# Layer 0's attention units interleaved with parts of the value projection and of the output projection

**Trace summary.** The page is one execution under the profiler, slowest core; times in us unless marked ns, Lnnn a source line. Parts: engine busy times, 40 slices in busy tenths (PEclk is TensorE's granted clock), DMA queues, the critical chain, the costliest instruction groups (busy, mean ns, idle before and its releaser), DMA issues.

```text
span 1636.0 us, 19846 instructions
## 1 busy us (share of the span) xinstructions
PE 1549.9 (95%) x7414; PEld 1288.4 (79%) x7415; DVE 1173.3 (72%) x894; ACT 985.4 (60%) x838; POOL 106.7 (7%) x77
## 2 busy tenths in 40 slices
PE   7988999999787999999997999999999999999994
PEld 7867888887676887888886887888888888888883
DVE  4865554456855888444444788888888888888986
ACT  4474433435564776334333777777777777777775
POOL 2600000000001200000001000101001001001000
PEclk9999999999896999999999999999999999999997
DMA  9823555554323999555656899999999999999992
GB/s 329 289 78 123 200 191 184 194 191 155 104 78 117 334 367 375 183 184 181 203 182 202 287 374 369 373 370 370 385 374 371 375 374 369 383 377 367 377 372 93
DMA packets 222060, 441.93 MB, mean 270 GB/s; under 512 B 10785, under 2 KB 10945, under 8 KB 222000
## 3 DMA queue, kind: packets, MB, share of 16 engines
q1 hardware_dynamic: 214752, 428.44, 73.2%
q0 software_dynamic: 7248, 12.64, 2.6%
HBM read 443.15 MB, written 10.53 MB: 277 GB/s over the span
## 4 chain that ended last, share of the span: by engine, by line
PE 90%; DVE 5%; ACT 2%; issue 1%; DMA 1%; POOL 0%; ACTq 0%; SPq 0%; POOLq 0%; DVEq 0%
PE ps L1159 27%; PE ps L1161 27%; PE ps L1160 27%; PE ps L1500 1%; DVE w_lo L803 1%; PE ps L1341 1%; PE ps L1342 1%; PE ps L1343 1%; PE ps L1259 1%; PE ps L1296 1%; PE ps L1273 1%; DVE sc L922 1%; ACT w_hi L524 1%; DVE sc L906 1%; PE ps L1427 0%
## 5 line engine op out<-in xcount | busy, mean ns | idle before, releaser
L803 DVE TENSOR_TENSOR w_lo<-raw,w_hi 128x2048 fp32r<-128x2048 f32 x406 | 943.8, 2334 | 314.4 <-ACT w_hi L524 314.3
L524 ACT ACTIVATE w_hi<-raw 128x2048 fp32r<-128x2048 f32 x406 | 777.5, 1916 | 313.2 <-PE ps L1161 300.4
L1159 PE MATMUL ps<-w_hi,act_hi 128*128 128x512 f32 x1376 | 544.7, 396 | 22.0 <-issue 9.8
L1161 PE MATMUL ps<-w_hi,act_lo 128*128 128x512 f32 x1376 | 539.1, 392 | 0.0
L1160 PE MATMUL ps<-w_lo,act_hi 128*128 128x512 f32 x1376 | 538.8, 392 | 0.0
L1159 PEld LDWEIGHTS ps<-w_hi,act_hi 128*128 128x128 f32 x1376 | 260.4, 189 | 78.7 <-issue 18.5
L1161 PEld LDWEIGHTS ps<-w_hi,act_lo 128*128 128x128 f32 x1376 | 260.0, 189 | 55.2
L1160 PEld LDWEIGHTS ps<-w_lo,act_hi 128*128 128x128 f32 x1376 | 260.3, 189 | 52.6
L1159 PE MATMUL ps<-w_hi,hT_hi 128*128 128x512 f32 x616 | 242.4, 393 | 0.0
L1161 PE MATMUL ps<-w_hi,hT_lo 128*128 128x512 f32 x616 | 240.2, 390 | 0.0
L1160 PE MATMUL ps<-w_lo,hT_hi 128*128 128x512 f32 x616 | 239.8, 389 | 0.0
(11 more groups left out here) (167 smaller groups left out, 891.3 us busy)
## 6 DMA issues: line engine op xcount, KB each, us to landing
raw<-in_moe_w_gate SPq DMA_DIRECT2D x112, 1024.0 KB, 7.2
raw<-in_moe_w_up SPq DMA_DIRECT2D x112, 1024.0 KB, 7.3
raw<-in_moe_w_down SPq DMA_DIRECT2D x112, 1024.0 KB, 6.9
raw<-in_ffn_w_gate SPq DMA_DIRECT2D x14, 1024.0 KB, 5.0
raw<-in_ffn_w_up SPq DMA_DIRECT2D x14, 1024.0 KB, 5.0
raw<-in_ffn_w_down SPq DMA_DIRECT2D x14, 1024.0 KB, 4.8
raw<-in_na_w_qkv SPq DMA_DIRECT2D x12, 1024.0 KB, 13.9
raw<-in_gqa_w_qkv SPq DMA_DIRECT2D x6, 1024.0 KB, 4.9
```

The source lines that it names most:

```text
L524: act.activation(w_hi[:, n % SPLIT], raw[:, n % RAW], ACT.Copy).then_inc(hi_ready, 1)
L803: dve.tensor_tensor(w_lo[:, n % SPLIT], raw[:, n % RAW], w_hi[:, n % SPLIT].bitcast(F32), ALU.subtract).then_inc(lo_ready, 1)
L1159: pe.matmul(out, hi, wh, start=start, stop=False)
L1161: return pe.matmul(out, lo, wh, start=False, stop=stop)
```

**Starting point.**

| what | value |
|---|---|
| median of three runs | 1641.39 us (1638.74 to 1643.2) |
| profiled execution, its own time | 1637.88 us |
| profiled execution, span | 1636.0 us |
| TensorE / VectorE / ScalarE busy in the span | 95% / 72% / 60% |
| first scores of layer 0 to the last matmul of its output projection | 74.61 to 145.4 us |
| first matmul of the feed-forward part of layer 0 | 148.32 us |
| granted clock between 95 and 96 us | 0.50 (1.00 from 74 to 92 us and from 97 us on) |
| VectorE busy between 90 and 98 us | 7.85 of 8 us |

**Computes.**

```python
def neighborhood_attention(h, w_qkv, rpb, w_o):      # 16 heads of 64
    qkv = h @ w_qkv                                  # 1024 x 3072
    ...
    s = jnp.einsum('bqhd,biqjhd->bhqij', q_r, k_nb) + bias
    p = softmax(s)
    ...
    o = jnp.einsum('bhqij,biqjhd->bqhd', p, v_nb)
    return o @ w_o                                   # 1024 x 1024

a = rmsnorm(h, norm_g[i, 0])
a = neighborhood_attention(a, na_w_qkv[j], na_rpb[j], na_w_o[j])
h = h + rmsnorm(a, norm_g[i, 1])
f = rmsnorm(h, norm_g[i, 2])
f = swiglu(f, ffn_w_gate[j], ffn_w_up[j], ffn_w_down[j])
```

**Change tried.** The second half of the values is made in four parts, run at units 0 to 3 (one tile first, kept, then the other, both in bank 7). Three of the four parts that the output projection takes from the first eight heads run at units 6, 7 and 8, and the fourth behind the loop; the four parts of the last eight heads follow, tile by tile. For this the pieces of the output weights come rows first. The attention output uses bank 6 alone, so the values of a unit wait for the split of the unit before. The first half of the values moves to banks 2 and 3: it waits for three copies of q and k instead of four, and the first unit's second scores wait for its copy. ScalarE and VectorE split the output weights' pieces at other units (VectorE at units 1, 4 and 5 instead of 1, 2 and 3), and the norm behind it takes its tiles in the order that `norms(3)` has. Layer 1's attention keeps its order, apart from the single output bank.

```diff
--- before.py
+++ after.py
...
@@ -255,7 +256,7 @@
 
             a, t = u // 2, u % 2
             dst = acts[:, 2 * a:2 * a + 2, t * P:(t + 1) * P]
-            src = ps[:, 6 + u % 2, 0:2 * P].rearrange("p (b n) -> p b n", b=2)
+            src = ps[:, 6, 0:2 * P].rearrange("p (b n) -> p b n", b=2)
             if layer == 0:
                 return dst.rearrange("p b (r c) -> p b r c", c=GRID_W), rows_of(src)
             return dst, src
@@ -317,20 +318,22 @@
                     pieces += [(w_down, (s - 1) * COLS, half * COLS) for half in range(2)]
             return pieces
 
-        front = (columns_then_halves(na_w_qkv[0], range(0, 3 * D, COLS)) + columns_then_halves(na_w_o[0], (0, COLS))
+        front = (columns_then_halves(na_w_qkv[0], range(0, 3 * D, COLS))
+                 + [(na_w_o[0], half * PK * P, c0) for half in range(2) for c0 in (0, COLS)]
                  + swiglu_pieces(ffn_w_gate[0], ffn_w_up[0], ffn_w_down[0])
                  + columns_then_halves(gqa_w_qkv[0], qkv1_columns) + columns_then_halves(gqa_w_o[0], (0, COLS)))
         assert len(front) == J0 and FFN_PIECES % RAW == 0 and FFN_PIECES % SPLIT == 0
 
 
         PRODUCTS = {1: (O0, 0, F0), 3: (Q1 - 2, 4, Q1), 5: (O1, 0, J0)}
+        BY_TILE = 1, 3
         TURN_BANK = {0: 4, 2: 0, 4: 4, 6: 4}
 
 
         SUMS = {(0, 0, 0): 1, (0, 1, 0): 2, (7, 0, 0): 21, (7, 1, 0): 22}
         ROOTS = {(0, 0): 1, (0, 1): 2, (7, 0): 15, (7, 1): 16}
         for k in PRODUCTS:
-            first = [(k, 0, 0), (k, 0, 1), (k + 1, 0, 0), (k, 1, 0)] if k == 3 else [
+            first = [(k, 0, 0), (k, 0, 1), (k + 1, 0, 0), (k, 1, 0)] if k in BY_TILE else [
                 (k, 0, 0), (k, 1, 0), (k, 0, 1), (k + 1, 0, 0)]
             for i, key in enumerate(first + [(k, 1, 1), (k + 1, 1, 0)]):
                 SUMS[key] = 2 + 6 * (k // 2) + i + 1
@@ -341,16 +344,22 @@
 
             return 2 * (T * (k // 2) + t) + half + 1
 
+        def product_bank(k, t, j):
+
+            return 7 if (k, t, j) == (1, 0, 0) else PRODUCTS[k][1] + 2 * t + j
+
         def product_ready(k, t, j):
 
 
 
             n = PRODUCTS[k][0]
+            if k == 1:
+                return (first_output, j + 1) if t == 0 else (piece_used, n + 3 + j)
             if k == 3:
-                return (tile0_done, 2 + j) if t == 0 else (piece_used, n + 1 + j)
+                return (tile0_done, 1 + j) if t == 0 else (piece_used, n + 1 + j)
             if j == 0:
                 return piece_used, n + 2
-            return (tile0_done, 1 if k == 1 else 4) if t == 0 else (piece_used, n + 4)
+            return (tile0_done, 3) if t == 0 else (piece_used, n + 4)
 
         block = ctx.enter_context(nc.Block())
 
@@ -552,7 +561,7 @@
                 free_junk(k, t, j)
                 sig, count = product_ready(k, t, j)
                 act.wait_ge(sig, count)
-                act.activation(junk[:, 0:COLS], ps[:, PRODUCTS[k][1] + 2 * t + j, :], ACT.Square,
+                act.activation(junk[:, 0:COLS], ps[:, product_bank(k, t, j), :], ACT.Square,
                                accum_out=sumsq[:, t, j:j + 1]).then_inc(sumsq_ready, 1)
 
             def keep_turned(k, t):
@@ -568,17 +577,17 @@
 
                 after = PRODUCTS[k][2]
                 act.preload_act_table(ACT.Sqrt)
-                if k == 3:
+                if k in BY_TILE:
                     split_until(after + 1)
                 square_product(k, 0, 0)
-                if k != 3:
+                if k not in BY_TILE:
                     square_product(k, 1, 0)
                     split_until(after + 1)
                 square_product(k, 0, 1)
                 root(k, 0)
                 square_h(k + 1, 0)
                 root(k + 1, 0)
-                if k == 3:
+                if k in BY_TILE:
                     square_product(k, 1, 0)
                 square_product(k, 1, 1)
                 if k == 5:
@@ -606,13 +615,31 @@
                 act.wait_ge(nrm_ready, T * 3 + t + 1)
                 act.activation(tok_hi[:, t, :], nrm[:, t, :], ACT.Copy).then_inc(tok_hi_ready, 1)
 
-            def keep_values(half):
-
-                act.wait_ge(piece_used, Q0 + 10 + 2 * half)
-                act.activation(v0[:, :, half * COLS:(half + 1) * COLS], ps[:, 4 + 2 * half:6 + 2 * half, :], ACT.Copy
-                               ).then_inc(qkv_kept[0], 1)
-
-            def attention(i, following, beside=lambda: None):
+            def keep_first_values():
+
+                act.wait_ge(piece_used, Q0 + 10)
+                act.activation(v0[:, :, 0:COLS], ps[:, 2:4, :], ACT.Copy).then_inc(qkv_kept[0], 1)
+
+            def keep_second_values(t):
+
+                act.wait_ge(value_made if t == 0 else piece_used, 1 if t == 0 else O0)
+                act.activation(v0[:, t, COLS:], ps[:, 7, :], ACT.Copy).then_inc(values_kept, 1)
+
+            def beside_first(u):
+
+                if u == 0:
+                    split_until(O0 + 1)
+                if u == 3:
+                    keep_second_values(1)
+                    split_until(O0 + 2)
+                if u == 4:
+                    split_until(O0 + 3)
+
+            def beside_second(u):
+                if u < SPLIT:
+                    split_until(O1 + u + 1)
+
+            def attention(i, beside, before_turned=lambda u: None):
 
                 s = att[i]
                 units = 2 * HEADS // 4
@@ -632,8 +659,7 @@
                             last = act.activation(sc[:, u % 2, q, :], src, ACT.Exp, bias=nmax[:, u % 2, q:q + 1],
                                                   accum_out=psums[:, u % 2, q:q + 1])
                         last.then_inc(s["exp_ready"], 1)
-                    if u == 1:
-                        beside()
+                    before_turned(u)
                     if 1 <= u <= units:
                         act.wait_ge(s["probs_turned"], u)
                         if u >= 3:
@@ -641,8 +667,7 @@
                         act.activation(pT[:, (u - 1) % 2].rearrange("p a n -> p (a n)"),
                                        ps[:, 4:6, :].rearrange("p b n -> p (b n)"), ACT.Copy
                                        ).then_inc(s["pT_ready"], 1)
-                    if u < SPLIT:
-                        split_until(following + u + 1)
+                    beside(u)
 
             def swiglu_both_tiles(base, s_of, job=None):
 
@@ -679,9 +704,9 @@
                 else:
                     act.activation(kT[:, chunks, :], ps[:, chunks, 0:SEQ], ACT.Copy).then_inc(qkv_kept[0], 1)
             split_until(O0)
-            keep_values(0)
+            keep_first_values()
             act.preload_act_table(ACT.Exp)
-            attention(0, O0, lambda: keep_values(1))
+            attention(0, beside_first, lambda u: keep_second_values(0) if u == 1 else None)
             split_until(F0)
             norms(1)
             act.preload_act_table(ACT.Silu)
@@ -712,7 +737,7 @@
                 act.activation(head_std[:, j, :, 0:heads], head_ms[:, j, :, 0:heads], ACT.Sqrt).then_inc(heads_std, 1)
             act.preload_act_table(ACT.Exp)
             keep_heads(2)
-            attention(1, O1)
+            attention(1, beside_second)
             split_until(J0)
             norms(5)
             act.preload_act_table(ACT.Exp)
@@ -841,13 +866,13 @@
             def norms(k):
 
 
-                n, bank, after = PRODUCTS[k]
+                after = PRODUCTS[k][2]
 
                 def scale(t, j):
 
                     dve.wait_ge(sumsq_ready, SUMS[k, t, j])
                     cols = slice(j * COLS, (j + 1) * COLS)
-                    dve.tensor_tensor(nrm[:, t, cols], ps[:, bank + 2 * t + j, :], gain[:, 1, cols], ALU.mult
+                    dve.tensor_tensor(nrm[:, t, cols], ps[:, product_bank(k, t, j), :], gain[:, 1, cols], ALU.mult
                                       ).then_inc(scaled_ready, 1)
                     if j == 0:
                         link(dve.tensor_scalar(part[:, t:t + 1], sumsq[:, t, 0:1], 1.0 / D, EPS, ALU.mult, ALU.add))
@@ -858,7 +883,7 @@
                     scale(t, 1)
                     beside()
                     inverse(k, t)
-                    done = 2 * T if t == 1 else 2 if k == 3 else 3
+                    done = 2 * T if t == 1 else 2 if k in BY_TILE else 3
                     dve.wait_ge(scaled_ready, 2 * T * (k // 2) + done)
                     dve.scalar_tensor_tensor(h[:, t, :], nrm[:, t, :], rstd[:, t:t + 1], h[:, t, :],
                                              ALU.mult, ALU.add).then_inc(h_ready, 1)
@@ -888,7 +913,7 @@
                     split_until(after + SPLIT)
                     keep_turned(k + 1, 1)
 
-            def attention(i, following):
+            def attention(i, pieces_by):
 
                 s = att[i]
                 units = 2 * HEADS // 4
@@ -927,8 +952,7 @@
                         lo, src = outputs(i, u - 3, act_lo)
                         hi, _ = outputs(i, u - 3, act_hi.bitcast(F32))
```

(73 more changed lines are left out.)

**Effect.** The kernel needs nearly the same time, 0.13% less.

The changed kernel takes 1637.28 us (median of 20 executions, 1635.21 to 1639.69), the kernel before, timed beside it, 1638.70 us (20 executions, 1636.46 to 1643.2). The ratio is 0.9987, with a 95% interval of 0.9981 to 0.9993: faster by 0.13%, about 2.1 us, and clear of noise.

A forecast was written before the change was run, and what follows sets the result against it. TensorE was taken to bound the changed stretch: 70.8 to 68.3 us saves 2.5, an earlier value projection 1.1, with 0.4 and 0.4 given back. That is 2.8 us less, 1638.6 us, range 1634.8 to 1642.2.

The forecast's parts named there:

- units 4 and 5 would starve: Layer 0's attention loop: without product parts, two VectorE splits of 2.28 us make TensorE wait 2.5 and 1.7 us.
- 1.1 us of small waits at the start: Start of layer 0's attention stretch: small TensorE waits of 1.1 us, counted in 6.2 us of waits in all.
- the last values wait about 0.9 us for the single bank: Layer 0's last values: they wait 0.9 us for the split of the unit before, as there is one output bank.
- term of 1.1 us for an earlier start of the first values: Before layer 0's attention loop: the value projection starts 1.1 us earlier, no longer waiting for the fourth copy.
- 0.8 us charged to the norm and to a leftover of half clock: 0.4 us back for one more VectorE multiply before the first feed-forward product, and 0.4 for leftover half clock.
- the forecast's rival: Successive splits starve TensorE longer, clock falls over product parts, layer 1's units lose 0.5 us each: near 1644; no separate chance.

**Why the prediction was right in its outcome, and which of its terms were wrong.**

The forecast was that the change fills waits of TensorE and moves no work away, that layer 0's attention and output projection would go from 70.8 to 68.3 us, and that the kernel would take 1638.6 us, 2.8 less, within a range of 1634.8 to 1642.2, most likely within 0.3% of before. It took 1637.28 us; the ratio was 0.9987 (0.9981 to 0.9993), a gain of about 2.1 us. The forecast started from 1641.39 us for the kernel before, which over more executions takes 1638.70; from there the forecast gain gives 1635.9 us. So the gain was 0.7 us too large, and that the whole time still came out 1.3 us too high says nothing of the reasoning.

The main cause of the gain: in layer 0's loop of attention units, each of 4 heads by 128 queries, parts of other products stand where TensorE waited for VectorE's scaling. These waits fell from 6.3 to 3.2 us. First scores to the last matmul of the output projection fell by 2.38 us (70.37 to 67.99). Each group of parts was undone alone: with the values' second half in one block again the stretch was 4.76 us longer, with the three early output parts behind the loop again 2.82 us longer.

Why so little of this was left: these two sum to 7.6 us, yet the change gained 2.4 there. More than half of the difference was paid to the placing of two splits of output weights (VectorE's subtraction that makes a weight piece's low part, 2.28 us each) in neighbouring units that have no product part. VectorE's cycle was 6.04 and 5.37 us there instead of 4.22, TensorE waited 2.33 and 0.30 us behind them, and its clock fell to 0.50 of 2.4 GHz behind the longer wait. With these splits alone moved to units that have parts, the stretch took 65.25 us, 2.74 less. That leaves about 2.5 us. The single output bank is a part of it: put alone into the kernel before it made the stretch 1.46 us longer, but in the changed kernel a product part stands behind the last values, so that 1.02 us of wait are left where 0.93 were before. The rest was not separated. The two undone groups do not add up cleanly in any case: with the values in one block the waits at units 4 and 5 were 2.02 and 1.70 us instead of 2.33 and 0.30, and half clock fell on a product part.

Point by point:

- That units 4 and 5 would starve, with waits of 2.5 and 1.7 us and the half clock hidden in the second, was right: measured were 2.33 and 0.30 us, and the 1.40 us by which transposes and values were longer at half clock fill what is missing from the second. With the three early output parts moved behind the loop the clock stayed at 1.00 there, and the second wait was 1.70 us.
- The 1.1 us of small waits at the start are in part found: one wait of 0.56 us for the scaling, in front of the transposes of unit 3, and 2.25 us instead of 1.93 from the first scores to the next product (74.22 to 76.47, and 74.61 to 76.54), where the second scores stand behind the copy of the first values out of banks 2 and 3.
- That the last values wait about 0.9 us for the single bank was right: 1.02. In layer 0 the next part then no longer waits for the last output, where the kernel before waited 0.93.
- The term of 1.1 us for an earlier start of the first values was too large. They do start 1.27 us earlier against the last matmul of q and k, but then wait 0.29 for a piece's split, and 0.76 us remain at the first scores. Over the six profiles with the changed attention that wait was 0 to 0.93 us, and from the last matmul of q and k to the first scores it took 11.52 to 12.57 us, 12.10 on average, against 12.51 and 12.61 with the old one: a gain of about 0.5 us on average, and of nearly nothing in two profiles.
- The 0.8 us charged to the norm and to a leftover of half clock were too much. The way from the projection's last matmul to the fourth split of feed-forward weights is 0.08 us longer. The feed-forward's first matmuls ran at a clock of 0.50 (146 to 148 us) and cost nothing more, since before the change the piece after them had waited 1.39 us for VectorE: from the first piece to the next it is 4.40 us (145.67 to 150.07) against 4.41 (148.32 to 152.73).
- The step that failed: layer 1 stood in the forecast's rival only, as 0.5 us for each of its units, and not in the sum. There the single bank brings nothing, because no product part uses bank 7, and costs 1.38 us, all of it at the last unit. With two banks for layer 1 alone the wait was gone (4.72 us instead of 6.11). The earlier units keep their time (9.88 and 9.89 us from the fourth last to the last transposes), as other work stands between the values of two units.

The rows give 0.76 + 2.38 - 0.08 - 1.38 = 1.68 us, and 1.4 us with 0.5 for the first term; both are inside the interval of 1.1 to 3.1 us that the ratio leaves. The forecast gain of 2.8 stayed near by luck: the costs behind the projection, set 0.7 us too high, covered half of what layer 1 took.

The moment at which the clock falls is not fixed by the code. With only layer 1's output banks changed back, the code of layer 0 is that of the changed kernel, and behind the same wait of 2.33 us the transposes took 1.09 us, at full clock, and the values behind them 2.84, where the changed kernel's profile has transposes of 1.97 us and values of 2.10:

```profile
103.54 1.09 PE L1283 MATMUL ps<-cst,sc 128*128 128x128 f32 x8 [2.33 <-DVE sc L947]
104.56 2.84 PE L1297 MATMUL ps<-pT,v 128*64 128x128 f32 x16
```

Behind the wait of 2.07 us the granted clock was 0.50 in the kernel before and 1.00 when its output bank alone was changed, though the matmuls up to that wait are the same. The Trainium skill's page "TensorE: Matmul & The Clock Gate" says in its section "What's actually happening" that the moment of a change of clock differs between runs of the same code. It tells this of the rise when matmuls begin; the profiles here show the same of the fall.

**What to carry to other kernels.**

An interleaved part is worth the wait that it covers, so first list the waits unit by unit, and put the side engines' bulk work (here splits of 2.28 us) into the units where the main engine has extra work, not into those left bare: that placing was worth as much as the whole change (2.74 us of the stretch against 2.38). With it and with two output banks in layer 1 the kernel took 0.9960 (0.9945 to 0.9974) of the time before. When a buffer is taken from a helper that two stages share, look at the stage that gains nothing; here it paid 1.4 us, and with two banks there again the 1.4 us were back. Gains of a few microseconds in a kernel whose other stages move by 2.5 us between executions are read from stretches of the trace and then confirmed with repeated timing.

**What the runs showed of the hardware that was not expected.**

Half clock had a price only where TensorE set the pace. In the units of the loop that VectorE paces, three units took 14.62 us with a granted clock of 0.50 in them (0.55 over 3 us, 94 to 97) and 14.62 us with 1.00 throughout, and a unit behind a wait of 2.33 us took 5.36 us with the drop and 5.37 without. When the drop fell on a product part (0.57 between 113 and 117 us, with the values in one block), it cost 1.63 us. Waits as short as 1.70 to 2.33 us, in stretches of scores, transposes and values, stood in front of these drops; the wait of 2.07 us did so in one profile and not in another, and so did the wait of 2.33 us.
